# First inverse steps of each tile on VectorE, the sample tile's inverse on GpSimd, semaphores cleared by ranges, tails stored ahead of the w_o loads

## The chip, the cores and the metric

The program runs on all 8 cores of one Trainium2 chip, each core with its own share of the output rows. The time is the device time of the slowest core in microseconds. Engines: PE (TensorE), DVE (VectorE), ACT (ScalarE), POOL (GpSimd) and SP (SyncE), which here only issues DMAs; each works through its own instructions in order and waits on semaphores.

## The reference

One inference step of an encoder layer over 16 meta tokens and 2048 prompt tokens, and over a second group of 32 sample tokens. The part that the change touches is the delta rule: the tokens are cut into chunks, and each chunk needs the inverse of a unit lower triangular matrix per head.

```python
proj = hp @ w_in[l]                                   # then short conv + SiLU on q/k/v
kk = jnp.einsum('bhnid,bhnjd->bhnij', k, k)
A = jnp.where(strict, beta[..., :, None] * kk * decay, 0.0)
T = A + jnp.eye(chunk, dtype=A.dtype)
W = lax.linalg.triangular_solve(T, (beta * jnp.exp(G))[..., None] * k, left_side=True, lower=True, unit_diagonal=True)
U = lax.linalg.triangular_solve(T, beta[..., None] * v, left_side=True, lower=True, unit_diagonal=True)
def step(S, xs):                                      # the chunks one after the other
    u = U_c - jnp.einsum('bhck,bhkv->bhcv', W_c, S)
    o = jnp.einsum('bhck,bhkv->bhcv', qd_c, S) + jnp.einsum('bhij,bhjv->bhiv', qk_c, u)
    S = gt_c[..., None, None] * S + jnp.einsum('bhck,bhcv->bhkv', kd_c, u)
# beside it: sliding-window attention with sinks; then
h = layer_norm(DEEP_ALPHA * h + mix @ w_o, ln1_g, ln1_b)
f = jnp.square(jax.nn.relu(h @ w_ff1)) @ w_ff2
return layer_norm(DEEP_ALPHA * h + f, ln2_g, ln2_b)
```

Further outputs are the last state of each group and the last three rows ahead of the convolution (the "tails").

## The kernel before

Three stages follow one another, each a block of its own with a barrier and a clearing of its semaphores at its end: `keys_stage` (names a_), which every core runs over all 2080 rows, since the state runs through all of them; `own_stage` (b_), attention and w_o for the core's own rows; `mlp_stage` (c_). Names with k_ are buffers kept from the first stage for the second.

**The first stage** cuts the frame into 18 tiles of 128 rows: tile 0 holds the meta tokens, tiles 1 to 16 the prompt, tile 17 (`SAMPLE`) the sample. It runs in 22 periods p = 0 to 21; in each, PE has three or four column units of h @ w_in (fp32 as three products, L183 to L185), and between their parts stand the steps of several tiles at once. On DVE in period p these are, in this order: scale the values of tile p-4 (L1142), transpose the inverse of tile p-5 (`turn_even`, L1147), a convolution (L1072), copies of pair rows (L1153, L1160), the triangular matrix of tile p-3 (`decayed_keys`, L1132), the residue of tile p-5 (L1170 to L1177), the new values u (L1184), the new state (L1191), and last the low part of the turned activations (`low`, L1052). The code of this order is `period(p)` and, for the last four, `own_period(p)`, where the splitting of w_in's own columns (`own_weights_low`, L1056) stands too.

**The inverse of a tile** takes a way of its own. In period p tile f = p-3 gets its matrix from DVE; ACT stores it to DRAM (`to_lanes`, L1557) and SP loads it back (`load_lanes`, L621, L623), one of the tile's 32 small blocks per partition and this four times over, so that each of four groups of partitions has a share of the columns. There the 32x32 inverse is built in 31 steps j = 0 to 30; a step is a product (L1682) and a sum (L1684), each waiting for the one ahead of it, over (j//4 + 1) x (31-j) elements. POOL does this (`inverses`), tile after tile, as each tile's lanes are there. SP stores the result and loads it in its place (`store_inverses` L632, `load_inverses` L643), four DMAs each; DVE's L1147 in period f+5 reads it, and PE's `pair_rows` (L825) waits for that. PE's `turn_keys` (L790) stands ahead of `pair_rows`, and waits for L1142.

The lanes lie in two buffers by the parity of the tile. The sample tile is outside this: in the last period, DVE itself does its 31 steps (`last_inverses`, L1209 and L1211), in five pieces between its other work; SP's `store_last_inverses` (L513) and `load_last_inverses` (L519) bring them in place for PE's `last_solve` (L899). POOL's last work in the stage is adding the window's mask to the attention bias (L1692).

**SP in the last period** loads the bias, three rows of w_o and the first attention rows, then has the two calls for the sample's inverse, then stores the last plain columns (L589), waits for the last product, loads four more rows of w_o (L709, 512 KB each), stores the tails (L711), waits until they have landed, and stores the two states (L714, L716).

**Between stages** four engines clear a quarter of the semaphores each, one semaphore at a time.

Of the kernel before, what the change touches and what calls it, by code (L numbers as in the profile page):

```python
# [19 lines left out]
ALU = mybir.AluOpType  # L20
# [52 lines left out]
SAMPLE, LAST_STEPS = TILES - 1, 2 * (SMALL - 1)  # L73
# [83 lines left out]
def clear_semaphores(nc, sems):  # L157

    with nc.Block() as block:
        @block.sync  # L160
        def _(sp):
            for sem in sems[0::4]:
                sp.sem_clear(sem)

        @block.scalar
        def _(act):
            for sem in sems[1::4]:
                act.sem_clear(sem)

        @block.vector  # L170
        def _(dve):
            for sem in sems[2::4]:
                dve.sem_clear(sem)

        @block.tensor
        def _(pe):
            for sem in sems[3::4]:
                pe.sem_clear(sem)
# [38 lines left out]
def keys_stage(nc, ctx, io, stored, state, e_cum, kept):  # L217
# [43 lines left out]
    lane_t = m.sb("lane_t", [P, 80])  # L261
    rn, u = m.sb("rn", [P, HEADS, HD]), m.sb("u", [P, HEADS, HD])
# [10 lines left out]
    last_term = pre[:, 0, 0:80]  # L273
# [11 lines left out]
    k_norms beta_done kd_done kk_full at_done v_turned v_done at_out lanes_in0 lanes_in1 lane_steps nn_out  # L285
    nn_in even_turned r_full r_copied x_full x_done ks_full rn_first rn_done y_head_full y_head_copied low_full
    low_done y_full u_done s_scaled snew_full state_done masks_copied rel_full rel_copied rel_out skew_out
    bias_in sample_in last_steps last_ks last_rn_first last_rn last_nn_out last_nn_in last_y last_u last_scaled last_snew
# [150 lines left out]
    def lane_steps(t, j=SMALL - 1):  # L439

        return 2 * ((SMALL - 1) * t + j - EMPTY)

    def lane_step(t, j):

        w, n = SMALL - 1 - j, j // SHARES + 1
        shape = [P, n, w]
        term = lane_t[:, 0:n * w].rearrange("l (c r) -> l c r", r=w)
# [8 lines left out]
    def _(sp):  # L456
# [51 lines left out]
        def store_last_inverses():  # L508

            sp.wait_ge(s["last_steps"], LAST_STEPS)  # L510
# [150 lines left out]
        for p in range(PERIODS + OWN_PERIODS):  # L661
# [27 lines left out]
            if p == PERIODS + 3:  # L689
                load_first_bias()  # L690
                load_first_rows()
                store_last_inverses()
                load_last_inverses()
# [10 lines left out]
        for g in products(PERIODS + OWN_PERIODS - 1):  # L704
            if g in PLAIN:
                store_plain(g)
# [3 lines left out]
        sp.wait_ge(s["conv_done"], len(CONVS))  # L710
        sp.dma_start(io["conv_tails"], tails[:, :, :, :]).then_inc(stored["tails_out"], 16)  # L711
# [305 lines left out]
    def _(dve):  # L1017
# [180 lines left out]
        def last_inverses(first, end):  # L1198

            if first == 0:  # L1200
                dve.wait_ge(s["lanes_in1"], by(SAMPLE // 2, LANES_IN))
                dve.wait_ge(s["conv_done"], len(CONVS))
            for j in range(first, end):
                w, n = SMALL - 1 - j, j // SHARES + 1
                term = last_term[:, 0:n * w].rearrange("l (c r) -> l c r", r=w)
                _, here, left, right = lane_step(SAMPLE, j)
                if j:
                    dve.wait_ge(s["last_steps"], 2 * j)
                dve.tensor_tensor(term, left, right, ALU.mult).then_inc(s["last_steps"], 1)  # L1209
                dve.wait_ge(s["last_steps"], 2 * j + 1)  # L1210
                dve.tensor_tensor(here, here, term, ALU.add).then_inc(s["last_steps"], 1)  # L1211
# [30 lines left out]
        def period(p):  # L1242
# [39 lines left out]
            for i in SPLITS.get(p, ()):  # L1282
                own_weights_low(i)

        def own_period(p):
# [7 lines left out]
            if last:  # L1293
                last_inverses(0, 9)
            copy_pair_rows(t)
            if last:
                last_inverses(9, 14)
# [5 lines left out]
            if last:  # L1303
                last_inverses(14, 19)
# [4 lines left out]
            if last:  # L1309
                last_inverses(19, 25)  # L1310
# [5 lines left out]
            if last:  # L1316
                last_inverses(25, SMALL - 1)
# [3 lines left out]
            if last:  # L1321
                last_residue()
            new_state(t)
            for i in splits[2:]:
                own_weights_low(i)
# [344 lines left out]
    def _(pool):  # L1670
# [1124 lines left out]
```

## Time and profile before

| | us |
|---|---|
| median of 3 runs (lowest, highest) | 958.21 (950.17, 977.66) |
| profiled execution | 955.23 |
| its span (core 3; all cores 938.2 to 953.1) | 953.1 |
| first stage, to the last DVE instruction | 0 to 613.4 |
| second stage, from its first product | 624.5 |
| third stage, from its first load | 733.2 |
| DVE busy in the span | 601.6 (63%) |
| POOL busy in the span | 404.0 (42%) |
| PE busy in the span | 806.0 (85%) |

The profiled execution took 955.23 us, 2.1 us more than the span from its first to its last instruction. The shares are averages over stages with different limits: POOL's 404 us lie nearly all between 116 and 573 us, where it is busy in most of each slice.

### The profile page before, as it was taken

Reading aid. Unit: us, or ns where it says so; the run is one execution under the profiler, and the core shown is the slowest. Engines: PE = TensorE matmul, PEld = TensorE weight load, DVE = VectorE, ACT = ScalarE, POOL = GpSimd, SP = SyncE. Lnnn points to the kernel's source line nnn. Section 1 sums busy time; section 2 is a strip of 40 time slices with the busy share of each in tenths; the row PEclk is TensorE's granted clock in tenths of the full one; section 3 lists DMA queues with packets and bytes.
Section 4 is the critical chain, followed back from the end, with each engine's and each line's share of the span. In section 5 each row is a group of like instructions: output and inputs, shape, how many; then the busy total and the mean of one; then the engine's idle time right before and its main releaser. Section 6 shows DMA issues by size and latency. Waiting matters only on the chain. (4 is left out here: it accounts for less than half of the span.)

```text
span 953.1 us, 19673 instructions; the slowest of 8 cores (938.2 to 953.1 us)
## 1 busy us (share of the span) xinstructions
PE 806.0 (85%) x7102; PEld 725.4 (76%) x7102; DVE 601.6 (63%) x1326; ACT 466.7 (49%) x1301; POOL 404.0 (42%) x1044
## 2 busy tenths in 40 slices
PE   1576988999999999998989997549994999999994
PEld 0565777888888778877878886448762899999993
DVE  5755666778778877864767666536553566655554
ACT  3464774675566566655554550045331454543331
POOL 0621157878878878887788780152000000000000
PEclk9976997999899999999999797757997788899998
DMA  5614434342443443436455445360001855565531
GB/s 165 191 35 117 127 91 124 102 111 76 114 116 83 111 105 88 106 84 155 104 147 158 113 126 180 112 188 13 1 34 55 285 159 173 160 188 180 179 92 46
DMA packets 129834, 114.22 MB, mean 120 GB/s; under 512 B 69293, under 2 KB 111957, under 8 KB 129738
## 3 DMA queue, kind: packets, MB, share of 16 engines
q1 hardware_dynamic: 110154, 110.60, 40.6%
q10 hardware_dynamic: 19584, 2.36, 1.7%
q8 instruction: 57, 0.93, 0.4%
q14 instruction: 39, 0.32, 0.1%
HBM read 93.28 MB, written 21.48 MB: 120 GB/s over the span
## 5 line engine op out<-in xcount | busy, mean ns | idle before, releaser
L1682 POOL TENSOR_TENSOR a_lane_t<-a_lane_a,a_lane_n 128x60 f32<-128x60 f32 (+24 forms) x511 | 178.9, 350 | 100.9 <-DMA a_lane_a<-scratch_at_lanes 61.2
L183 PE MATMUL a_product<-a_h_hi,a_w_hi 128*128 128x384 f32 (+4 forms) x544 | 199.8, 367 | 5.4 <-ACT a_row L1439 3.8
L1684 POOL TENSOR_TENSOR a_lane_n<-a_lane_n,a_lane_t 128x60 f32<-128x60 f32 (+24 forms) x511 | 177.2, 347 | 40.0
L184 PE MATMUL a_product<-a_h_lo,a_w_hi 128*128 128x384 f32 (+4 forms) x544 | 182.2, 335 | 0.0
L185 PE MATMUL a_product<-a_h_hi,a_w_lo 128*128 128x384 f32 (+4 forms) x544 | 181.8, 334 | 0.0
L183 PEld LDWEIGHTS a_product<-a_h_hi,a_w_hi 128*128 128x128 f32 x544 | 110.5, 203 | 16.2 <-ACT a_row L1439 4.5
L2596 DVE TENSOR_TENSOR c_w_lo<-c_raw,c_w_hi 128x1024 fp32r<-128x1024 f32 x64 | 78.4, 1225 | 64.0 <-ACT c_w_hi L2541 64.0
L184 PEld LDWEIGHTS a_product<-a_h_lo,a_w_hi 128*128 128x128 f32 x544 | 111.6, 205 | 0.1
L185 PEld LDWEIGHTS a_product<-a_h_hi,a_w_lo 128*128 128x128 f32 x544 | 111.1, 204 | 0.1
L1072 DVE SCALAR_TENSOR_TENSOR a_row<-a_pre,a_taps,a_row 128x384 f32<-128x384 f32 (+2 forms) x156 | 93.9, 604 | 10.3 <-ACT a_row L1439 6.1
L2541 ACT ACTIVATE c_w_hi<-c_raw 128x1024 fp32r<-128x1024 f32 x64 | 67.4, 1054 | 44.5 <-PE c_product L185 39.5
L183 PE MATMUL c_product<-h_t_hi,c_w_hi 128*128 128x260 f32 x256 | 77.7, 304 | 0.0
L185 PE MATMUL c_product<-h_t_hi,c_w_lo 128*128 128x260 f32 x256 | 77.6, 303 | 0.0
L184 PE MATMUL c_product<-h_t_lo,c_w_hi 128*128 128x260 f32 x256 | 77.6, 303 | 0.0
L183 PE MATMUL c_product<-c_mid_hi,c_w_hi 128*128 128x260 f32 x256 | 72.9, 285 | 0.0
L185 PE MATMUL c_product<-c_mid_hi,c_w_lo 128*128 128x260 f32 x256 | 72.3, 283 | 0.0
L184 PE MATMUL c_product<-c_mid_lo,c_w_hi 128*128 128x260 f32 x256 | 72.1, 282 | 0.0
L1403 ACT ACTIVATE a_h_hi<-a_turn 128x512 fp32r<-128x512 f32 (+2 forms) x36 | 20.1, 560 | 105.5 <-PE a_turn L750 105.4
L183 PEld LDWEIGHTS c_product<-h_t_hi,c_w_hi 128*128 128x128 f32 x256 | 55.4, 216 | 1.7 <-issue 1.7
L184 PEld LDWEIGHTS c_product<-h_t_lo,c_w_hi 128*128 128x128 f32 x256 | 55.4, 216 | 0.0
L185 PEld LDWEIGHTS c_product<-h_t_hi,c_w_lo 128*128 128x128 f32 x256 | 55.4, 216 | 0.0
L750 PE MATMUL a_turn<-k_masks,a_x 128*128 128x128 f32 (+1 forms) x136 | 25.2, 315 | 27.6 <-DVE a_x L1045 16.8
(282 smaller groups left out, 1710.3 us busy)
## 6 DMA issues: line engine op xcount, KB each, us to landing
c_raw<-in_w_ff SPq DMA_DIRECT2D x64, 512.0 KB, 3.6
a_lane_a<-scratch_at_lanes SPq DMA_DIRECT2D x72, 128.0 KB, 3.1
a_x<-in_x SPq DMA_DIRECT2D x16, 512.0 KB, 4.3
a_own_landed<-in_w_own SPq DMA_DIRECT2D x10, 512.0 KB, 5.4
a_raw<-in_w_kv SPq DMA_DIRECT2D x9, 512.0 KB, 8.0
k_kc<-scratch_proj SPq DMA_DIRECT2D x18, 256.0 KB, 4.0
a_vc<-scratch_proj SPq DMA_DIRECT2D x18, 256.0 KB, 3.5
scratch_proj<-a_row SPq DMA_DIRECT2D x8, 576.0 KB, 3.5
```

The lines of the kernel that those rows point to most:

```text
L183: pe.matmul(out, w_hi, x_hi, start=first, stop=False)
L184: pe.matmul(out, w_hi, x_lo, start=False, stop=False)
L185: return pe.matmul(out, w_lo, x_hi, start=False, stop=last)
L750: last = pe.transpose(turn_bank[:, k * P:k * P + w], x_of(t)[:, j * P:j * P + P], ident[0:w, 0:w])
L1072: last = dve.scalar_tensor_tensor(out, pre[:, p, k:k + n], taps[:, un, k:k + 1], out, ALU.mult, ALU.add)
L1403: act.activation(h_hi[:, 4 * half:4 * half + 4, at_col:at_col + w], heads4(turn_bank)[:, :, 0:w], ACT.Copy).then_inc(s["hi_done"], 1)
L1682: pool.tensor_tensor(term, left, right, ALU.mult).then_inc(s["lane_steps"], 1)
L1684: pool.tensor_tensor(here, here, term, ALU.add).then_inc(s["lane_steps"], 1)
L2541: act.activation(w_hi[:, n % SPLIT, :, :], raw[:, n % STAGED, :, :], ACT.Copy).then_inc(s["w_hi_done"], 1)
L2596: dve.tensor_tensor(w_lo[:, n % SPLIT, :, :], raw[:, n % STAGED, :, :], w_hi[:, n % SPLIT, :, :].bitcast(F32), ALU.subtract).then_inc(s["w ...
```

## The change

Four edits. (1) For every tile from 1 on the first five steps of the inverse (`FIRST_STEPS = 5`) are done by DVE, with a term buffer of its own, at the end of period f+3; POOL waits for them by the semaphore `lane_started` and does steps 5 to 30. (2) The sample tile goes the same way: its steps leave DVE's last period, five of them are done at the end of period 20, and POOL does the rest after tile 16 and ahead of the bias. SP's store and load of that inverse come after the plain stores of two of the last three units instead of ahead of all of them. (3) `clear_semaphores` sorts the numbers and clears each unbroken run by one instruction, on SP alone. (4) The tails are stored ahead of the first attention rows of the second stage, and so ahead of the last four w_o loads.

```diff
-SAMPLE, LAST_STEPS = TILES - 1, 2 * (SMALL - 1)
+SAMPLE, FIRST_STEPS = TILES - 1, 5
...
+    nums = sorted(sem.num for sem in sems)
+    runs = [[nums[0], nums[0] + 1]]
+    for num in nums[1:]:
+        if num == runs[-1][1]:
+            runs[-1][1] = num + 1
+        else:
+            runs.append([num, num + 1])
     with nc.Block() as block:
         @block.sync
         def _(sp):
-            for sem in sems[0::4]:
-                sp.sem_clear(sem)
-
-        @block.scalar
...
+            for first, end in runs:
+                sp.sem_clear(range(first, end))
...
+    lane_first = m.sb("lane_first", [P, 56])
...
-        return 2 * ((SMALL - 1) * t + j - EMPTY)
+        if t == 0:
+            return 2 * (j - EMPTY)
+        return 2 * (SMALL - 1 - EMPTY + (SMALL - 1 - FIRST_STEPS) * (t - 1) + j - FIRST_STEPS)
...
             if p == PERIODS + 3:
                 load_first_bias()
+                sp.wait_ge(s["conv_done"], len(CONVS))
+                sp.dma_start(io["conv_tails"], tails[:, :, :, :]).then_inc(stored["tails_out"], 16)
                 load_first_rows()
-                store_last_inverses()
-                load_last_inverses()
...
-        for g in products(PERIODS + OWN_PERIODS - 1):
-            if g in PLAIN:
-                store_plain(g)
+        *sooner, latest = products(PERIODS + OWN_PERIODS - 1)
+        for g in sooner:
+            store_plain(g)
+        store_last_inverses()
+        load_last_inverses()
+        store_plain(latest)
...
-        sp.wait_ge(s["conv_done"], len(CONVS))
-        sp.dma_start(io["conv_tails"], tails[:, :, :, :]).then_inc(stored["tails_out"], 16)
...
-        def last_inverses(first, end):
...
+        def first_inverse_steps(t):
+
+            dve.wait_ge(s[f"lanes_in{t % 2}"], by(t // 2, LANES_IN))
+            for j in range(FIRST_STEPS):
+                term, here, left, right = lane_step(t, j, lane_first)
+                if lane_started(t, j):
+                    dve.wait_ge(s["lane_started"], lane_started(t, j))
+                dve.tensor_tensor(term, left, right, ALU.mult).then_inc(s["lane_started"], 1)
+                dve.wait_ge(s["lane_started"], lane_started(t, j) + 1)
+                dve.tensor_tensor(here, here, term, ALU.add).then_inc(s["lane_started"], 1)
...
+            if f:
+                first_inverse_steps(f)
...
             new_state(t)
+            if f is not None:
+                first_inverse_steps(f)
             for i in splits[2:]:
                 own_weights_low(i)
...
             pool.wait_ge(s[f"lanes_in{t % 2}"], by(t // 2, LANES_IN))
-            for j in range(0 if t else EMPTY, SMALL - 1):
+            if t:
+                pool.wait_ge(s["lane_started"], lane_started(t))
+            for j in range(FIRST_STEPS if t else EMPTY, SMALL - 1):
...
+        inverses(SAMPLE)
         pool.wait_ge(s["bias_in"], 32)
```

On DVE, at the border of two periods in the middle of the first stage, there stood before the new state, the low part, the values of the next period, and the transpose of the inverse:

```order
L1191 TENSOR_TENSOR s_state<-s_state,a_one 128x256
L1052 TENSOR_TENSOR a_h_lo<-a_turn,a_h_hi 128x4x128
L1142 TENSOR_TENSOR a_v_120<-a_inv,a_k_length 128x256 x2
L1147 STREAM_TRANSPOSE a_nn_even<-a_nn_116 128x256
L1072 SCALAR_TENSOR_TENSOR a_row<-a_pre,a_taps,a_row 128x384 x3
```

In the changed kernel the same place, from the low part on, is (a_lane_first is DVE's term buffer, a_lane_n the inverse that is being built; the lines are one less in number):

```order
L1051 TENSOR_TENSOR a_h_lo<-a_turn,a_h_hi 128x4x128
L1204 TENSOR_TENSOR a_lane_first<-a_lane_a,a_lane_n 128x31
L1206 TENSOR_TENSOR a_lane_n<-a_lane_n,a_lane_first 128x31
L1204 TENSOR_TENSOR a_lane_first<-a_lane_a,a_lane_n 128x30
L1206 TENSOR_TENSOR a_lane_n<-a_lane_n,a_lane_first 128x30
L1204 TENSOR_TENSOR a_lane_first<-a_lane_a,a_lane_n 128x29
L1206 TENSOR_TENSOR a_lane_n<-a_lane_n,a_lane_first 128x29
L1204 TENSOR_TENSOR a_lane_first<-a_lane_a,a_lane_n 128x28
L1206 TENSOR_TENSOR a_lane_n<-a_lane_n,a_lane_first 128x28
L1204 TENSOR_TENSOR a_lane_first<-a_lane_a,a_lane_n 128x54
L1206 TENSOR_TENSOR a_lane_n<-a_lane_n,a_lane_first 128x2x27
L1141 TENSOR_TENSOR a_v_122<-a_inv,a_k_length 128x256 x2
```

Ten instructions have come in, between the low part and the scaling of the values (L1141).

On SP, the end of the first stage before, from the sample's inverse to the clears:

```order
L513 DMA scratch_nn_lanes<-a_lane_n 8x8x32 x4
L519 DMA a_nn_116<-scratch_nn_lanes 32x8x32
L589 DMA scratch_proj<-a_shift 128x288
L589 DMA scratch_proj<-a_first_plain 128x288 x2
L709 DMA k_staged_72<-in_w_o 128x1024
L709 DMA k_staged_73<-in_w_o 128x1024
L709 DMA k_staged_74<-in_w_o 128x1024
L709 DMA k_staged_75<-in_w_o 128x1024
L711 DMA out_conv_tails<-a_tails 128x72
L714 DMA out_state_prompt<-k_prompt_state 128x256
L716 DMA out_state_sample<-k_sample_state 128x256
```

and in the changed kernel:

```order
L587 DMA scratch_proj<-a_shift 128x288
L587 DMA scratch_proj<-a_first_plain 128x288
L511 DMA scratch_nn_lanes<-a_lane_n 8x8x32 x4
L517 DMA a_nn_116<-scratch_nn_lanes 32x8x32
L587 DMA scratch_proj<-a_first_plain 128x288
L710 DMA k_staged_72<-in_w_o 128x1024
L710 DMA k_staged_73<-in_w_o 128x1024
L710 DMA k_staged_74<-in_w_o 128x1024
L710 DMA k_staged_75<-in_w_o 128x1024
L713 DMA out_state_prompt<-k_prompt_state 128x256
L715 DMA out_state_sample<-k_sample_state 128x256
```

The tails are gone from this place (they now stand ahead of the loads of the first attention rows), and of the plain stores two stand ahead of the sample's inverse. The clears behind it are one instruction where there were 28.

## Rows read from the trace of the kernel before

**Rows 1.** Waits of DVE at L1147 (total us, times), the instructions of one line.
```profile
  DMA a_nn<-scratch_nn_lanes: 37.6, 13
```
**Rows 2.** Waits of POOL: engine, line, releaser, total us, times, longest.
```profile
POOL a_lane_t L1682 <- DMA a_lane_a<-scratch_at_lanes: 61.2, 10, 40.1
```
**Rows 3.** Timeline of POOL: start us, us busy, line, tiles, [idle before <-releaser].
```profile
136.66 0.24 POOL L1682 TENSOR_TENSOR a_lane_t<-a_lane_a,a_lane_n 128x31 f32<-128x31 f32 x1 [6.79 <-DMA a_lane_a<-scratch_at_lanes]
...
303.22 0.24 POOL L1682 TENSOR_TENSOR a_lane_t<-a_lane_a,a_lane_n 128x31 f32<-128x31 f32 x1
...
306.78 0.28 POOL L1682 TENSOR_TENSOR a_lane_t<-a_lane_a,a_lane_n 128x52 f32<-128x52 f32 x1
...
330.00 0.21 POOL L1684 TENSOR_TENSOR a_lane_n<-a_lane_n,a_lane_t 128x8 f32<-128x8 f32 x1
330.54 0.24 POOL L1682 TENSOR_TENSOR a_lane_t<-a_lane_a,a_lane_n 128x31 f32<-128x31 f32 x1 [0.33 <-DMA a_lane_a<-scratch_at_lanes]
...
572.58 0.21 POOL L1684 TENSOR_TENSOR a_lane_n<-a_lane_n,a_lane_t 128x8 f32<-128x8 f32 x1
```
**Rows 4.** Timeline of SP: the store and the load of one tile's inverse.
```profile
330.24 1.79 SPq L632 DMA_DIRECT2D scratch_nn_lanes<-a_lane_n  x4
334.86 1.83 SPq L643 DMA_DIRECT2D a_nn<-scratch_nn_lanes  x4
```
**Rows 5.** Timeline of DVE: first and last L1147 of sixteen, and one period between.
```profile
173.05 0.44 DVE L1147 STREAM_TRANSPOSE a_nn_even<-a_nn 128x256 f32<-128x256 f32 x1
...
310.54 0.45 DVE L1147 STREAM_TRANSPOSE a_nn_even<-a_nn 128x256 f32<-128x256 f32 x1 [2.33 <-DMA a_nn<-scratch_nn_lanes]
...
334.34 0.69 DVE L1052 TENSOR_TENSOR a_h_lo<-a_turn,a_h_hi 128x512 fp32r<-128x512 f32 x1 [0.44 <-ACT a_h_hi L1403]
335.21 0.75 DVE L1142 TENSOR_TENSOR a_v<-a_inv,a_k_length 128x256 f32<-128x256 f32 x2 [0.17 <-PE a_inv L803]
338.11 0.45 DVE L1147 STREAM_TRANSPOSE a_nn_even<-a_nn 128x256 f32<-128x256 f32 x1 [2.15 <-DMA a_nn<-scratch_nn_lanes]
...
581.49 0.45 DVE L1147 STREAM_TRANSPOSE a_nn_even<-a_nn 128x256 f32<-128x256 f32 x1 [2.99 <-DMA a_nn<-scratch_nn_lanes]
```
**Rows 6.** Timeline of PE in the same stretch.
```profile
336.16 0.66 PE L790 MATMUL a_inv<-k_masks,k_kc 128*128 128x128 f32 x4
338.61 0.57 PE L825 MATMUL a_one<-a_nn_even,a_at 32*32 32x32 f32 x24 [0.20 <-DVE a_nn_even L1147]
```
**Rows 7.** Timeline of DVE in the last period: the sample tile's inverse and the end.
```profile
581.86 0.15 DVE L1209 TENSOR_TENSOR a_pre<-a_lane_a,a_lane_n 128x31 f32<-128x31 f32 x1
...
584.11 0.21 DVE L1209 TENSOR_TENSOR a_pre<-a_lane_a,a_lane_n 128x52 f32<-128x52 f32 x1
...
596.04 4.58 DVE L1211 TENSOR_TENSOR a_lane_n<-a_lane_n,a_pre 128x60 f32<-128x60 f32 x1
...
605.29 0.17 DVE L1211 TENSOR_TENSOR a_lane_n<-a_lane_n,a_pre 128x8 f32<-128x8 f32 x1
...
612.95 0.42 DVE L1234 TENSOR_TENSOR k_sample_state<-k_sample_state,a_fr 128x256 f32<-128x256 f32 x1 [0.72 <-PE a_fr L908]
```
**Rows 8.** Timeline of POOL and of PE in the last period.
```profile
596.01 4.54 POOL L1692 TENSOR_TENSOR k_bias<-k_bias,k_window 128x2048 f32<-128x2048 f32 x1 [23.21 <-DMA k_window<-in_window]
...
602.88 1.96 PE L867 MATMUL a_one<-a_rn,a_nn 64*64 64x64 f32 x16 [3.33 <-DVE a_rn L1177]
610.11 1.07 PE L899 MATMUL a_turn<-k_sample_rn,a_nn 32*32 32x64 f32 x16 [0.52 <-DMA a_nn<-scratch_nn_lanes]
```
**Rows 9.** Timeline of SP at the end of the first stage.
```profile
612.16 0.50 SPq L711 DMA_DIRECT2D out_conv_tails<-a_tails  x1
619.46 0.34 SPq L714 DMA_DIRECT2D out_state_prompt<-k_prompt_state  x1
```
**Rows 10.** PE's clears of L178 in three stretches: ns min/median/max, first to last start.
```profile
L178 PEldq EVENT_SEMAPHORE_RANGE_CLEAR  x28: 56/56/63, 620.9 to 624.1; - x28
...
L178 PEldq EVENT_SEMAPHORE_RANGE_CLEAR  x15: 56/56/56, 731.2 to 732.8; - x15
...
L178 PEldq EVENT_SEMAPHORE_RANGE_CLEAR  x9: 56/56/56, 951.5 to 952.8; - x9
```
**Rows 11.** Timeline of PE: the first product of the second stage.
```profile
624.54 2.08 PE L1860 MATMUL b_prod<-k_q,k_kc 64*128 64x128 f32 x16 [11.63 <-PEq L159]
```

More of the change, by code:

```diff
@@ L161, in _ @@
         def _(sp):
-            for sem in sems[0::4]:
-                sp.sem_clear(sem)
-        @block.scalar
[L166 to L178, printed above, removed]
+            for first, end in runs:
+                sp.sem_clear(range(first, end))
 def three_products(pe, out, w_hi, w_lo, x_hi, x_lo, first, last):
@@ L272, in keys_stage @@
     rel = u[0:HEADS, :, :].rearrange("p h c -> p (h c)")[:, 0:REL]
-    last_term = pre[:, 0, 0:80]
     banks = [m.ps(f"product{p}") for p in range(2)]
@@ L284, in keys_stage @@
     gate_in_done kc_in0 kc_in1 kc_in2 vc_in gate_full gates_copied cum_full cum_copied gb_full decay_done end_copied gate_exps k_turned k_summed k_logged
-    k_norms beta_done kd_done kk_full at_done v_turned v_done at_out lanes_in0 lanes_in1 lane_steps nn_out
+    k_norms beta_done kd_done kk_full at_done v_turned v_done at_out lanes_in0 lanes_in1 lane_steps lane_started nn_out
     nn_in even_turned r_full r_copied x_full x_done ks_full rn_first rn_done y_head_full y_head_copied low_full
     low_done y_full u_done s_scaled snew_full state_done masks_copied rel_full rel_copied rel_out skew_out
-    bias_in sample_in last_steps last_ks last_rn_first last_rn last_nn_out last_nn_in last_y last_u last_scaled last_snew
+    bias_in sample_in last_ks last_rn_first last_rn last_nn_out last_nn_in last_y last_u last_scaled last_snew
     last_state""".split()
@@ L439, in lane_steps, with lane_started, lane_step @@
     def lane_steps(t, j=SMALL - 1):
-        return 2 * ((SMALL - 1) * t + j - EMPTY)
-    def lane_step(t, j):
+        if t == 0:
+            return 2 * (j - EMPTY)
+        return 2 * (SMALL - 1 - EMPTY + (SMALL - 1 - FIRST_STEPS) * (t - 1) + j - FIRST_STEPS)
+    def lane_started(t, j=FIRST_STEPS):
+        return 2 * (FIRST_STEPS * (t - 1) + j)
+    def lane_step(t, j, room=lane_t):
         w, n = SMALL - 1 - j, j // SHARES + 1
         shape = [P, n, w]
-        term = lane_t[:, 0:n * w].rearrange("l (c r) -> l c r", r=w)
+        term = room[:, 0:n * w].rearrange("l (c r) -> l c r", r=w)
         here = lane_n[:, t % 2, 0:n, j + 1:SMALL]
@@ L508, in store_last_inverses @@
         def store_last_inverses():
-            sp.wait_ge(s["last_steps"], LAST_STEPS)
+            sp.wait_ge(s["lane_steps"], lane_steps(SAMPLE))
             columns = io["nn_lanes"][1].rearrange("(c q) l r -> q l c r", q=SHARES)
@@ L1196, in copy_relative @@
             dve.tensor_scalar(rel, one1[0:HEADS, 0:REL], float(HD ** 0.5), None, ALU.mult).then_inc(s["rel_copied"], 1)
-        def last_inverses(first, end):
[L1200 to L1211, printed above, removed]
+        def first_inverse_steps(t):
[7 more added lines that the diff above has]
+                dve.tensor_tensor(here, here, term, ALU.add).then_inc(s["lane_started"], 1)
         def last_residue():
@@ L1292, in own_period @@
             slot(p - 1, 2)
-            if last:
-                last_inverses(0, 9)
             copy_pair_rows(t)
-            if last:
-                last_inverses(9, 14)
             place_pair(t)
@@ L1302, in own_period @@
                 left_keys(f)
-            if last:
-                last_inverses(14, 19)
             residue(t)
@@ L1309, in own_period @@
             if last:
-                last_inverses(19, 25)
+                last_residue()
             take_over(t)
@@ L1315, in own_period @@
                 copy_gates(ahead)
-            if last:
-                last_inverses(25, SMALL - 1)
             update(t)
@@ L1320, in own_period @@
                 copy_sums(ahead)
-            if last:
-                last_residue()
             new_state(t)
+            if f is not None:
+                first_inverse_steps(f)
             for i in splits[2:]:
```

## The prediction

> **What bounds the kernel now.** I read the clock and span of the cores first, then the waits by engine, then the timelines of POOL, SP, DVE and PE over one period. The third stage is PE without a gap and the change leaves it alone, so everything turns on the first stage and the borders between stages.
>
> In the waits, DVE stands at its transpose L1147 for 37.6 us in 13 of 17 tiles, for the inverse coming back from DRAM [rows 1]. POOL waits for lanes only 61.2 us in ten times, 40.1 of them before its first tile [rows 2]. Its tiles 1 to 16 run from 136.66 to 572.79 [rows 3], less 61.2 - 40.1 - 6.8 = 14.3 us of waits: 421.8 / 16 = **26.4 us a tile**. The transposes of tiles 1 and 16 are 408.4 us apart [rows 5], 15 periods of **27.2 us**. So POOL is busy nearly all of each period, and a reader will think it is the bound.
>
> It is half of it. What closes is a loop over two periods. Tile f's matrix is made in period f+3, its inverse is needed at the transpose of period f+5. Take the period that starts with the transpose at 310.54 [rows 5]: its DVE work ends at 334.34 + 0.69 = 335.03, R = **24.5 us** after the transpose. POOL starts the tile of that period at 330.54, as its lanes land [rows 3], **4.5 us ahead** of that end. Then come 26.4 us of steps, then the way back: tile 7 ended on POOL at 330.21 and its transpose began at 338.11, **7.9 us** [rows 3 to 5], with the store issued at once and the load 4.6 us later. Sum: 24.5 - 4.5 + 26.4 + 7.9 = 54.3 for two periods, 27.15 for one, against 27.2 measured. The loop is the period. PE is the next limit close under it: at the transposes it waits only 0.20 us where DVE waits 2.15 [rows 5, 6].
>
> **The change, part by part.**
>
> *Steps taken from POOL.* The first five steps of tile 7 took 306.78 - 303.22 = 3.56 us on POOL [rows 3], so 26.4 - 3.6 = 22.8 us stay.
>
> *Steps given to DVE.* The same five shapes on DVE took 584.11 - 581.86 = **2.25 us** for ten instructions [rows 7]. They stand at the end of the period, behind the low part. That is the point of this change: POOL's start is no longer the landing of the lanes, 4.5 us ahead of the period's end, but the period's end plus 2.25 us. POOL's part of the tile is 3.6 us shorter and begins 6.7 us later. The loop is now 24.5 + 2.25 + 22.8 + 7.9 = 57.45 for two periods: **28.7 us a period**, 1.5 more. Over 15 periods that is +22.5 us.
>
> Nor do the ten instructions fill DVE's wait for free. Scaling of the values (L1142) comes behind them, and PE's L790 waits for it: it began at 336.16, 0.2 us after L1142 ended at 335.96 [rows 5, 6]. So PE, in order, stands some 2.1 us at L790 in each period. It gets part of this back at later waits for DVE. For the loop above I count nothing more, since DVE would stand at the transpose anyway.
>
> At the start of the stage the period of tile 0 is not bound by inverses; its end moves by the 2.25 us, so +2.3 for the transpose of tile 1. Together **+25 us** up to the last transpose. Bounds: if the way back or POOL's steps turn out shorter, the floor is DVE's own period, 24.5 + 2.25 + 0.17 + 0.75 = 27.7, or +0.5 a period, +8 in all. Upwards, half a microsecond more on POOL and half on the way back give 29.2 a period, +32. I take 25, since each term is read off a row.
>
> *The last period.* It lasts from 581.49 to 612.95 + 0.42, 31.9 us. In it DVE does 62 instructions of the sample's inverse, and one of them stands 4.58 us while POOL adds the bias, 4.54 us from 596.01 [rows 7, 8]; PE then waits 3.33 us at L867 [rows 8]. Without them PE saves that wait and about 1 us of lesser ones: **-4.4 us**, between 0 and -8. The sample's inverse must be there in time: POOL starts it at the end of period 20, about 1 us ahead of the last transpose, ends 21.8 us behind it, and from the last step to PE's L899 it took 610.11 - 605.46 = 4.65 us [rows 7, 8]; so 26.5 us behind the transpose, just inside the 27.5 left. That is the low end's condition: any more and it becomes the end of the stage. SP has two plain stores ahead of it, whose units are done by then.
>
> *Tails.* Before, SP issues them at 612.16 behind four loads of w_o and goes on at 619.46 [rows 9], 6.1 us after DVE's end at 613.37. Now they have landed long before, and SP stores the last state about 0.1 us after DVE's end: **-6.2 us**. If the loads of w_o were late for ACT in the second stage, up to 2 us of this would come back; they are issued no later relative to the end of the stage.
>
> *Clears.* PE's 28 clears run from 620.9 to 624.1 and the first product comes at 624.54 [rows 10, 11]. One clear on SP takes one pitch, about 0.1 us: -3.3 us. At the second border 15 clears, -1.7; at the end 9 in two groups, -1.0. Together **-6.0 us**.
>
> *POOL's order.* The bias follows the sample's inverse, so it runs from about 22 to 26.5 us behind the last transpose. A DVE instruction with both inputs in SBUF met it before and lost 4.5 us [rows 7, 8]; now the ones at risk are the scaling of the state and the sample's residue, neither of which is last. I count 0.
>
> The Trainium skill (SBUF — State Buffer, on the shared port pair) says that VectorE and GpSimd share one pair of ports as an exclusive lock, and that the one which starts second blocks for the whole instruction. The 4.58 us row agrees. By that rule a further 4.5 us would be lost if the bias hit the sample's final steps; the sum would then be 4.5 us higher.
>
> **Sum**, on the profiled execution's 955.2 us: + 25 - 4.4 - 6.2 - 6.0 = 963.6; some tenths come off where single periods are bound by PE and not by the loop, so **963 us**. The profiled execution stands 3 us under the median of 958.2, within which runs of this kernel differ anyway; I don't correct for it. The change is then slower by 0.5%, which counts as no change: about 2% is what a measurement of this kernel can tell.
>
> **Rivals.**
>
> *A. The longer loop, as above: 963 us.* For it: every term has its row, and the same sum gives the period before to 0.1 us. Chance 0.57.
>
> *B. DVE's own period is the limit.* If the way back takes less than 7 us and POOL meets less of DVE's work, nothing waits for the inverse and the period is 27.7: 955.2 + 8 - 16.6 = 947 us. For it: the way back is DMA latency with no floor shown. Against: DVE waited for the inverse in 13 of 17 tiles. Chance 0.23.
>
> *C. POOL was the bound and nothing else.* Then the period falls with POOL's tile until PE binds it: PE stands idle about 1.5 us of a period, so 25.7, and 15 x -1.5 = -22: 955.2 - 22 - 16.6 = 917 us; half of that gain gives 928. It needs POOL to start before DVE's period ends, which the new wait excludes. Against: 330.54 is ahead of 335.03 [rows 3, 5]. Chance 0.07.
>
> *D. Slower by more than 2%: the two engines meet on every tile.* Its place is the end of each period: in periods 18 to 20 the ten DVE steps are followed by splits of own weights, 1.2 us each, while POOL starts its steps; and POOL, starting 6.7 us later, now lies under other DVE work with two SBUF inputs. If this costs POOL 2 us a tile and the way back rises by 1 us, two periods take 60.5, one 30.2: +3.0 x 15 + 2.3 = +47, or 955 + 47 - 16.6 = 986 us. From +36 us in the stage on (29.5 a period) it is over 2%. Chance 0.13. The Trainium skill's rule above is what would do it.
>
> **The numbers.** The predicted time is A's, 963. The range takes in B and A's upper bound (+32 instead of +25, and the tails' 2 us), and a part of D: 944 to 977; outside lie C and most of D, 0.2. Faster by over 2% (under 939) is C and a corner of B: 0.09. Slower by over 2% (over 977): 0.14. The rest, 0.77, is no change.
>
> **What would show it.** In the changed kernel: POOL's first product of a tile released by DVE, not by a DMA, some 2.3 us behind the low part; POOL some 22.8 us a tile with gaps of 5 to 6 us; transposes of tiles 1 and 16 some 430 us apart; PE waiting about 2 us at `turn_keys` for the values; between the first stage's last DVE instruction and the second's first product about 1.5 us instead of 11.2. Transposes under 410 us apart would sink A; a gap over 4 us at the border would sink the terms for tails and clears. The prediction is wrong as a whole if POOL still starts as the lanes land.

## The result, and the profile after

The changed kernel took 960.08 us (median of 20 runs, 954.7 to 983.32) against 953.18 us of the kernel before (median of 20, 948.45 to 989.82); the ratio is **1.0059, 95% interval 1.0033 to 1.0084**. That is 5.6 us more on 953, where the sum gave 963 against 955.2 of the profiled execution, 7.8 more. Some executions of either kernel are slower by some per cent, with a lower granted clock on the cores of one die; the ratio rests on the others alone and is therefore smaller than the ratio of the two medians. The profiled execution of the changed kernel took 958.44 us, its slowest core (core 2) spans 956.7.

| mean over the 8 cores, us | before | after | forecast of the difference |
|---|---|---|---|
| transpose of tile 1 behind that of tile 0 | 29.1 | 31.2 | +2.3 |
| one period, tiles 1 to 16 | 27.15 | **28.67** | +1.5 |
| last transpose to the start of DVE's last instruction of the stage | 32.1 | 25.4 | -4.4 |
| from there to the second stage's first product | 10.7 | 1.8 | -9.5 |
| second stage, to the first load of the third | 109.0 | 107.1 | -1.7 |
| third stage | 215.7 | 209.5 | -1.0 |

So a small difference in the total is made of two large ones that cancel: the first stage is longer by 25 us from the first transpose to the last (26 with the 1.5 us by which the first came later), and all that stands behind it is shorter by 24, of which some 5 in the third stage are not the change's (last section). The core means count from each core's own start, and the first transpose already scatters by several us from core to core; differences under 2 us in one row of the table are not to be read, but for the second row, which is a mean over 15 periods of 8 cores (27.0 to 27.4 before, 28.1 to 28.9 after).

First the waits by engine after (columns: engine, tile, line, releaser, total us, times, longest; the lines of the file moved by one to nine, so L1146 is L1147 of before and L789 is L790):

```profile
POOL a_lane_t L1673 <- DVE a_lane_n L1206: 118.0, 17, 18.8
PE a_inv L789 <- DVE a_v L1141: 31.7, 16, 3.8
DVE a_nn_even L1146 <- DMA a_nn<-scratch_nn_lanes: 21.5, 14, 3.5
```

Before, POOL waited for lanes ten times at this line [rows 2]; now it waits in all 17 tiles for DVE's last first step (L1206). PE has a new wait of 31.7 us in 16 tiles at L789. DVE's wait for the inverse has shrunk from 37.6 to 21.5 us [rows 1] though the period grew, since the ten instructions stand in it. Who waits less has gained nothing here. These are core 2's waits, tile 0's included. In the mean of the cores DVE waits for the inverse at 10 or 11 of the transposes of tiles 1 to 16, 16.4 us in all (before 12, 30.0 us); at the others the inverse was there when DVE came.

TensorE's side of the same: between the transposes of tiles 1 and 16 PE is idle 3.2 us a period instead of 2.1, and the mean granted clock is 0.946 instead of 0.966 (means of the cores). So the longer period holds more waiting and more work at the lower level of 1.2 GHz; whether the clock adds to the loop or only fills its gaps no run here separates.

One period after. DVE at the end of a period and at the next transposes (columns as in [rows 5]):

```profile
320.22 0.69 DVE L1051 TENSOR_TENSOR a_h_lo<-a_turn,a_h_hi 128x512 fp32r<-128x512 f32 x1 [0.45 <-ACT a_h_hi L1392]
320.82 0.18 DVE L1204 TENSOR_TENSOR a_lane_first<-a_lane_a,a_lane_n 128x31 f32<-128x31 f32 x1
...
322.86 0.21 DVE L1206 TENSOR_TENSOR a_lane_n<-a_lane_n,a_lane_first 128x54 f32<-128x54 f32 x1
322.99 0.75 DVE L1141 TENSOR_TENSOR a_v<-a_inv,a_k_length 128x256 f32<-128x256 f32 x2
325.17 0.45 DVE L1146 STREAM_TRANSPOSE a_nn_even<-a_nn 128x256 f32<-128x256 f32 x1 [1.43 <-DMA a_nn<-scratch_nn_lanes]
...
355.45 0.45 DVE L1146 STREAM_TRANSPOSE a_nn_even<-a_nn 128x256 f32<-128x256 f32 x1 [2.83 <-DMA a_nn<-scratch_nn_lanes]
```

POOL's tile between them, to the first row of the next tile, and PE's new wait:

```profile
323.21 0.27 POOL L1673 TENSOR_TENSOR a_lane_t<-a_lane_a,a_lane_n 128x52 f32<-128x52 f32 x1 [4.32 <-DVE a_lane_n L1206]
...
346.58 0.21 POOL L1675 TENSOR_TENSOR a_lane_n<-a_lane_n,a_lane_t 128x8 f32<-128x8 f32 x1
352.09 0.28 POOL L1673 TENSOR_TENSOR a_lane_t<-a_lane_a,a_lane_n 128x52 f32<-128x52 f32 x1 [5.30 <-DVE a_lane_n L1206]
```

```profile
323.88 0.63 PE L789 MATMUL a_inv<-k_masks,k_kc 128*128 128x128 f32 x4 [1.79 <-DVE a_v L1141]
```

```profile
346.81 1.80 SPq L630 DMA_DIRECT2D scratch_nn_lanes<-a_lane_n  x4
352.16 1.78 SPq L641 DMA_DIRECT2D a_nn<-scratch_nn_lanes  x4
```

The loop can be read off these rows. From the transpose at 325.17 to POOL's next start at 352.09 is 26.9 us, against 24.5 + 2.25 = 26.75 forecast. POOL's tile lasts 346.79 - 323.21 = 23.6 here and 22.7 in the mean of tiles 1 to 16, against 22.8. The way back is 355.45 - 346.79 = 8.7 us here, 6.3 in the tile before, and 7.9 was taken. Then POOL stands 5.3 us, with nothing to do until DVE is through. This period, 30.3 us, is one of the longer ones. Over two periods the terms with the mean tile and the way back of the forecast are 26.9 + 22.7 + 7.9 = 57.5, or 28.7 for one. The means over all cores are 27.1 for the start (from tile 3 on), 22.7 for the tile and 7.9 for the way back. That these three add up to two periods is no proof by itself, since each begins where the one ahead of it ends; the proof is that POOL's start is released by DVE in all 17 tiles, and what happens below when that start is moved.

The exit of the first stage. DVE, POOL and PE, then SP:

```profile
613.58 0.45 DVE L1146 STREAM_TRANSPOSE a_nn_even<-a_nn 128x256 f32<-128x256 f32 x1 [3.08 <-DMA a_nn<-scratch_nn_lanes]
...
630.80 2.92 DVE L1184 TENSOR_TENSOR k_prompt_state<-k_second_state,a_e_end 128x256 f32<-128x256 f32 x1
...
638.25 0.42 DVE L1229 TENSOR_TENSOR k_sample_state<-k_sample_state,a_fr 128x256 f32<-128x256 f32 x1 [1.36 <-PE a_fr L907]
```

```profile
608.83 1.13 POOL L1673 TENSOR_TENSOR a_lane_t<-a_lane_a,a_lane_n 128x52 f32<-128x52 f32 x1 [2.76 <-DVE a_lane_n L1206]
...
628.58 0.21 POOL L1675 TENSOR_TENSOR a_lane_n<-a_lane_n,a_lane_t 128x8 f32<-128x8 f32 x1
628.91 4.53 POOL L1684 TENSOR_TENSOR k_bias<-k_bias,k_window 128x2048 f32<-128x2048 f32 x1
```

```profile
634.76 1.07 PE L898 MATMUL a_turn<-k_sample_rn,a_nn 32*32 32x64 f32 x16 [1.94 <-DMA a_nn<-scratch_nn_lanes]
...
640.10 1.22 PE L1852 MATMUL b_prod<-k_q,k_kc 64*128 64x128 f32 x8 [1.89 <-PEq L166]
```

```profile
616.65 0.65 SPq L690 DMA_DIRECT2D out_conv_tails<-a_tails  x1
...
628.81 1.34 SPq L511 DMA_DIRECT2D scratch_nn_lanes<-a_lane_n  x4
...
638.69 0.34 SPq L715 DMA_DIRECT2D out_state_sample<-k_sample_state  x1
```

The last state is stored at 638.69, 0.02 us behind DVE's end, and the first product comes 1.4 us later: the gap of 11.2 us [rows 7, 11] is gone. The sample's inverse leaves POOL at 628.79, 15.2 us behind the transpose and not the 21.8 of the forecast, for POOL had begun it at 608.83, 4.8 us ahead of the transpose where the forecast had 1, and did it in 20.0 us. PE's L898 is still released by the DMA that brings this inverse back, after 1.94 us: here the sample's way is the last wait but one of the stage. On core 6 this wait is 4.74 us, on the six others under 0.6.

### The profile page after: what moved, and what is told of

The parts are those of the page before. It is cut to its first block and busy times, and to the rows that moved or that the text cites. A ratio compares the mean times of both kernels' runs of the same rounds, so it can differ in the third digit from the quotient of the medians.

```text
span 956.7 us, 19479 instructions; the slowest of 8 cores (939.7 to 956.7 us)
## 1 busy us (share of the span) xinstructions
PE 803.9 (84%) x7102; PEld 722.6 (76%) x7102; DVE 619.1 (65%) x1434; ACT 466.6 (49%) x1301; POOL 372.5 (39%) x936
## 5 line engine op out<-in xcount | busy, mean ns | idle before, releaser
L1673 POOL TENSOR_TENSOR a_lane_t<-a_lane_a,a_lane_n 128x75 f32<-128x75 f32 (+12 forms) x457 | 161.2, 353 | 193.6 <-DVE a_lane_n L1206 118.0
L175 PE MATMUL a_product<-a_h_hi,a_w_hi 128*128 128x384 f32 (+4 forms) x544 | 202.5, 372 | 5.1 <-ACT a_row L1428 3.6
L177 PE MATMUL a_product<-a_h_hi,a_w_lo 128*128 128x384 f32 (+4 forms) x544 | 184.4, 339 | 0.0
L1675 POOL TENSOR_TENSOR a_lane_n<-a_lane_n,a_lane_t 128x75 f32<-128x75 f32 (+12 forms) x457 | 163.4, 357 | 35.8
L177 PE MATMUL c_product<-h_t_hi,c_w_lo 128*128 128x260 f32 x256 | 72.9, 285 | 0.0
L175 PE MATMUL c_product<-h_t_hi,c_w_hi 128*128 128x260 f32 x256 | 72.9, 285 | 0.0
L176 PE MATMUL c_product<-h_t_lo,c_w_hi 128*128 128x260 f32 x256 | 72.8, 284 | 0.0
L175 PEld LDWEIGHTS c_product<-h_t_hi,c_w_hi 128*128 128x128 f32 x256 | 48.9, 191 | 1.7 <-issue 1.7
L177 PEld LDWEIGHTS c_product<-h_t_hi,c_w_lo 128*128 128x128 f32 x256 | 48.8, 191 | 0.0
L176 PEld LDWEIGHTS c_product<-h_t_lo,c_w_hi 128*128 128x128 f32 x256 | 48.8, 191 | 0.0
```

The lines of the kernel that those rows point to most:

```text
L175: pe.matmul(out, w_hi, x_hi, start=first, stop=False)
L176: pe.matmul(out, w_hi, x_lo, start=False, stop=False)
L177: return pe.matmul(out, w_lo, x_hi, start=False, stop=last)
```

## The experiments

All of them keep the computation whole. Ratios are to the kernel before, run beside it; periods and other parts are means over the 8 cores of one profiled execution each. In the diffs "..." marks lines that are left out.

**The first steps taken back.** The changed kernel with POOL doing all 31 steps:

```diff
-SAMPLE, FIRST_STEPS = TILES - 1, 5
+SAMPLE, FIRST_STEPS = TILES - 1, 0
...
-            if f:
-                first_inverse_steps(f)
...
-            if f is not None:
-                first_inverse_steps(f)
...
-            if t:
-                pool.wait_ge(s["lane_started"], lane_started(t))
```

> The changed kernel with the first five steps of each tile back on POOL; the sample's inverse (all 31 steps now on POOL), the clears and the tails stay as changed. Theory A (the loop over two periods got longer because POOL may start a tile only after the end of DVE's period): the period goes back to 27.2 us, 25 us less than changed, and the exits keep their gain: ratio to the kernel before 0.982 (0.978 to 0.986). Rival B (the first stage is slower for another reason, the sample's inverse or the new order on SP): the stage stays at 28.8 us a period, ratio 1.005.

Measured: **0.9809 [0.9737, 0.9881]**, 942.97 us. Period 27.16 us, as before; last period 27.3, border (from the start of the stage's last DVE instruction to the second stage's first product) 1.8. POOL and the end of DVE's period (core 4):

```profile
319.74 0.24 POOL L1667 TENSOR_TENSOR a_lane_t<-a_lane_a,a_lane_n 128x31 f32<-128x31 f32 x1
```

```profile
323.72 0.69 DVE L1051 TENSOR_TENSOR a_h_lo<-a_turn,a_h_hi 128x512 fp32r<-128x512 f32 x1 [0.45 <-ACT a_h_hi L1388]
```

POOL begins 4.7 us ahead of DVE's end at 324.41, as before (4.5). The other three parts of the change are worth 1.9% together, and the first steps of each tile take them all away and some more.

**Two steps instead of five.** The rival of the expectation, there called C (it is not the C of the prediction), says that what costs is the work added to DVE, so that two steps cost less than five; theory A says that two cost more, since POOL's start is gated all the same while its tile gets shorter by less.

```diff
-SAMPLE, FIRST_STEPS = TILES - 1, 5
+SAMPLE, FIRST_STEPS = TILES - 1, 2
```

> The changed kernel with 2 instead of 5 steps on DVE, at the same place. DVE's share falls from 2.25 to 0.86 us, POOL's rises from 22.8 to 25.1 us. Theory A: POOL still starts only behind the period's end, so two periods take 24.5 + 0.86 + 25.1 + 7.9 = 58.4, one 29.2 us: 5 to 7 us slower than the changed kernel, ratio to before 1.012. Rival C (what costs is the work added to DVE and PE's wait for the values behind it, one for one): 1.4 us less in each of 15 periods, 21 us faster than changed, ratio 0.984.

Measured: **1.008 [1.0038, 1.0123]**, 970.29 us, period 29.28. Fewer steps moved, and the period is longer than with five (28.67), as theory A's 29.2 has it; the rival's ratio of 0.984 lies far outside. By the ratios alone the two kernels can't be told apart (1.0059 against 1.008, where 1.012 was expected). Waits of this kernel (core 7):

```profile
POOL a_lane_t L1673 <- DVE a_lane_n L1206: 97.8, 15, 17.7
DVE a_nn_even L1146 <- DMA a_nn<-scratch_nn_lanes: 50.5, 11, 7.1
PE a_inv L789 <- DVE a_v L1141: 10.0, 14, 2.3
```

DVE waits for the inverse 50.5 us instead of 21.5, and PE waits at L789 only 10.0 instead of 31.7. In the mean of the cores the first is 47 us against 16 in tiles 1 to 16, the second 9.7 against 31.5. This excludes that the new wait at L789 sets the price: it fell by two thirds and the period rose. What both kernels share is the gate on POOL.

**The first steps alone.** The kernel before, with only the first edit for tiles 1 to 16; the sample tile, the clears and the tails as before:

```diff
-SAMPLE, LAST_STEPS = TILES - 1, 2 * (SMALL - 1)
+SAMPLE, LAST_STEPS, FIRST_STEPS = TILES - 1, 2 * (SMALL - 1), 5
...
+            if f:
+                first_inverse_steps(f)
...
+            if f is not None and f < SAMPLE:
+                first_inverse_steps(f)
...
-            for j in range(0 if t else EMPTY, SMALL - 1):
+            if t:
+                pool.wait_ge(s["lane_started"], lane_started(t))
+            for j in range(FIRST_STEPS if t else EMPTY, SMALL - 1):
```

> The kernel before with nothing but the first five steps of tiles 1 to 16 on DVE at the period's end. Theory A: 25 us slower than before, ratio 1.026 (1.015 to 1.035), with the period at 28.7 us and the borders of the stages as before. Rival B: ratio 1.000 to 1.005.

Measured: **1.0256 [1.0179, 1.0332]**, 986.9 us, period 28.86, with 1.026 and 28.7 expected. The part that costs and the three that gain multiply to the whole, 1.0256 x 0.9809 = 1.0060 against 1.0059; with intervals of 0.8% to either side this shows no interplay between them and can't exclude a small one.

**The same five steps, earlier.** In the changed kernel they are moved from the end of DVE's period to behind `update`, ahead of `copy_sums`:

```diff
             if t is not None:
                 update(t)
+            if f:
+                first_inverse_steps(f)
...
-            if f:
-                first_inverse_steps(f)
...
             update(t)
+            if f is not None:
+                first_inverse_steps(f)
             if ahead is not None:
                 copy_sums(ahead)
             new_state(t)
-            if f is not None:
-                first_inverse_steps(f)
```

> The changed kernel with DVE's five steps moved from the end of the period to behind the new values u, some 4 us earlier, about where the lanes land and where DVE waits 1.15 us for PE. Theory A: POOL starts 3.9 us earlier relative to the period's end, DVE's period grows by the part of 2.25 us that the wait does not cover, 1.1: two periods 22.8 + 22.8 + 7.9 = 53.5, one 26.8 to 27.3 us, some 22 to 28 us faster than changed, ratio 0.98. Rival C (the added work costs wherever it stands): as the changed kernel, 1.005.

Measured: **0.9801 [0.9731, 0.9871]**, 942.48 us, period 27.38 (26.8 to 27.3 expected). Same instructions, same number on each engine, some 2.6% less time than the changed kernel: 1.0059 against 0.9801. What costs is where the steps stand. Its waits (core 6):

```profile
POOL a_lane_t L1673 <- DVE a_lane_n L1206: 104.1, 17, 19.1
DVE a_nn_even L1146 <- DMA a_nn<-scratch_nn_lanes: 18.4, 11, 4.0
PE a_inv L802 <- DVE a_cum L1098: 14.4, 9, 5.4
```

POOL still waits for DVE in all 17 tiles, 104 us of it. The sum of an engine's waits did not tell the two kernels apart; only their place in the loop does. But nothing is won against POOL doing all the steps. PE now waits for `cum`, which stands behind the ten instructions, 11 to 16 us on each core; with POOL doing all the steps it has no such wait.

**The clears alone**, on the kernel before:

```diff
-            for sem in sems[0::4]:
-                sp.sem_clear(sem)
...
+            for first, end in runs:
+                sp.sem_clear(range(first, end))
```

The lines left out are the making of `runs`, as in the change, and the clears on the three other engines, which go.

> The kernel before with the clears of the semaphores by ranges on SyncE alone, nothing else of the change. My sum has -3.3 us at the first border, -1.7 at the second, -1.0 at the end: 6.0 us less, ratio 0.9937, between the first stage's last instruction and the second stage's first product some 7 us instead of 10.7. Rival: SyncE reaches the clears late (it stands behind the tails' chain), so the clears of PE were hidden and nothing is gained, ratio 1.000.

Measured: **0.9961 [0.9926, 0.9995]** (0.9937 expected). The border took 7.5 us in the mean instead of 10.7, so -3.2 (forecast -3.3); the second stage is 1.3 us shorter (forecast 1.7). What is left in the border is the tails (core 7):

```profile
618.25 0.46 SPq L703 DMA_DIRECT2D out_conv_tails<-a_tails  x1
624.93 0.34 SPq L706 DMA_DIRECT2D out_state_prompt<-k_prompt_state  x1
```

**The tails alone**, on the kernel before:

```diff
                 load_first_bias()
+                sp.wait_ge(s["conv_done"], len(CONVS))
+                sp.dma_start(io["conv_tails"], tails[:, :, :, :]).then_inc(stored["tails_out"], 16)
                 load_first_rows()
...
-        sp.wait_ge(s["conv_done"], len(CONVS))
-        sp.dma_start(io["conv_tails"], tails[:, :, :, :]).then_inc(stored["tails_out"], 16)
```

> The kernel before with the store of the conv tails moved ahead of the first rows, nothing else of the change. My sum has 6.2 us less, ratio 0.9935, and SyncE stores the last state some 0.1 us behind DVE's end. Rival: PE's 28 clears and the tails' wait lie beside each other, so that only about 3 us go, ratio 0.997.

Measured: **0.9942 [0.9908, 0.9977]**. The border is 5.1 us instead of 10.7: -5.6 (forecast -6.2). SP and DVE (core 3):

```profile
618.20 0.34 SPq L716 DMA_DIRECT2D out_state_sample<-k_sample_state  x1
```

```profile
622.81 0.06 DVE L2208 MEMSET b_consts<- 128x1 f32 x1 [4.63 <-PEq L159]
```

SP stores 0.03 us behind DVE's end at 618.17, and what keeps DVE then, 4.63 us behind PE's queue, is the clears. The two terms stand one behind the other and add: 3.2 + 5.6 = 8.8, and the changed kernel has 10.7 - 1.8 = 8.9. The rival that they lie beside each other falls.

**The sample's inverse on POOL alone**, on the kernel before, all 31 steps:

```diff
-            if last:
-                last_inverses(0, 9)
...
+        inverses(SAMPLE)
         pool.wait_ge(s["bias_in"], 32)
```

The four other calls of `last_inverses` go too, and SP's store and load of the inverse stand behind two plain stores, as in the changed kernel.

> The kernel before with the sample tile's inverse on GpSimd (all 31 steps), with clears and tails as before and no first steps on VectorE. My sum has 4.4 us less in the last period (31.9 to 27.5 us), between 0 and 8; the means over the cores of the changed kernel say 6.7. Theory: ratio 0.993 to 0.995, with the last period 26 to 28 us. Rival: with five more steps on GpSimd than in the changed kernel (3.6 us later) the sample's inverse is what ends the stage, and the last period is as long as before, ratio 1.000.

Measured: **0.9941 [0.9901, 0.9981]**. The last period is 26.1 us in the mean instead of 32.1, so -6.0; the border is 8.7 instead of 10.7, for which no separate run was made. SP's store and PE's use of the inverse (core 7), and the same use on core 5:

```profile
606.42 1.89 SPq L519 DMA_DIRECT2D scratch_nn_lanes<-a_lane_n  x4
```

```profile
613.98 1.08 PE L906 MATMUL a_turn<-k_sample_rn,a_nn 32*32 32x64 f32 x16
```

```profile
604.81 1.91 PE L906 MATMUL a_turn<-k_sample_rn,a_nn 32*32 32x64 f32 x16 [7.17 <-DMA a_nn<-scratch_nn_lanes]
```

On cores 7 and 2 PE's L906 has no wait before it. On the six others it waits 2.2 to 7.2 us for the inverse, so the rival is half right: with all 31 steps on POOL the sample's inverse does hold the end of the stage on most cores, and the gain is there all the same. The kernel with the first steps taken back shows the same, 3.4 to 7.6 us on seven cores.

The three single parts give 0.9961 x 0.9942 x 0.9941 = 0.9845; together they measured 0.9809 [0.9737, 0.9881].

**One issue off the loop.** With POOL doing all steps, SP's load of the identity lanes is issued ahead of the wait for the stored matrix:

```diff
-            sp.wait_ge(s["at_out"], by(t, 16 * BLOCKS32))
             if t >= 2:
                 sp.wait_ge(s["nn_out"], by(t - 2, LANE_LOADS))
             sp.dma_start(lane_n[:, t % 2, :, :], io["lane_one"]).then_inc(s[f"lanes_in{t % 2}"], 16)
+            sp.wait_ge(s["at_out"], by(t, 16 * BLOCKS32))
```

> The changed kernel without first steps on VectorE (as e1_no_first), and SyncE issues the load of the identity lanes ahead of its wait for the stored matrix instead of behind it. One issue, 0.4 us, goes off the way from the matrix to GpSimd's first step. By the two-period loop that is 0.2 us a period, 3 us in all, so ratio 0.978 against 0.981 of e1_no_first. Rival: the period is bound by DVE and PE where e1 stands, so that nothing moves, 0.981.

Measured: **0.9786 [0.9739, 0.9834]**, 930.93 us, period 27.03 against 27.16: 0.13 us a period, where the loop says 0.2. The direction agrees, and 0.978 was expected; but the ratios of the two kernels, which ran on different chips, overlap too far to confirm it.

**The same with the five steps in the middle.** The two edits, of the steps placed earlier and of the issue off the loop, in one kernel.

> e4_first_mid (five first steps on VectorE, behind the update of the state instead of at the period's end) with SyncE's load of the identity lanes ahead of the wait for the matrix, as in e8_early_ones. If in e4 the loop of two periods still ends the period, the 0.4 us come off it: 3 us in all, 0.977, level with e8 or a little under. If in e4 the period has become that of VectorE and TensorE, which the 11 waits of 18.4 us (against 14 of 40.1 in e1) and TensorE's nine waits of 14.4 us for cum at L802 speak for, nothing moves: 0.980, and e8 stays the best version.

Measured: **0.9731 [0.9676, 0.9785]**, 932.79 us, the best version run here; its interval overlaps that of the one before. It lies below both values that were expected, 0.977 and 0.980, though the first is inside the interval. Period 26.95 against 27.38: 0.43 us, twice what one issue of 0.4 us over two periods gives. So VectorE and TensorE did not bind the period there, or not alone. The traces say where the rest is: POOL starts 0.2 us sooner behind the transpose, as expected, and the way back is 8.3 instead of 9.3 us, of which the inverse's landing takes 0.8 (8.0 instead of 8.8 us behind POOL's last step) and the issue of its load 0.6 (4.4 instead of 5.0). Why SP comes to that load sooner stays open.

## Why the prediction was right, and which of its steps were not

- **The loop over two periods** carried the forecast, and it held: 28.67 us a period in the mean over the cores against 28.7, +22.8 us over 15 periods against +22.5. Four kernels bear it out: taking the gate away gives the old period (27.16), two steps instead of five give a longer one (29.28; by the same sum 24.5 + 0.9 for four instructions on DVE + (26.4 - 1.6) + 7.9 = 58.1, so 29.05, with 1.6 for the two steps on POOL, 303.22 to 304.80 in the timeline of before), the part alone costs it (28.86), and the same steps ahead of the period's end don't (27.38).
- **Rival B** (DVE's own period, 27.7) is not what happened, but it is near: the cores' mean wait of DVE for the inverse is 1.0 us a period, and 28.67 less 1.0 is 27.7, B's own figure; at five or six of 16 transposes DVE did not wait at all. **Rival C** (POOL alone) is excluded by the result itself: POOL's tile is 22.7 us instead of 26.3 and the period is longer. **Rival D** (collisions beyond those of before) did not come: POOL's tile took 22.7 us, and the 22.8 of the forecast were read where DVE works beside it too. The longest product of POOL took 1.24 us after and 1.34 before. The sample tile's same 52 instructions took 20.0 us, so what stretches a tile on POOL is in both kernels and stayed as it was; no run here isolates it.
- **The wait at L789** came as forecast: 31.7 us in 16 tiles, 2.0 each. As far as the sum of the loop shows it cost nothing more.
- **The start**, +2.1 against +2.3, is no confirmation: the scatter from core to core is larger, 27.3 us between the first two transposes on the core shown before and 35.7 on the one shown after, and the kernel that has no first steps at all has 31.2 in the mean too, as the changed one.
- **The last period** was mis-sized: -4.4 forecast (0 to -8), -6.7 in the mean, -6.0 in the kernel with this part alone, -4.8 with the first steps taken back. The step that failed is "that wait and about 1 us of lesser ones": PE's idle time in the last period fell from 8.8 to 3.3 us in the mean of the cores, 5.6 and not 4.4. In the kernel with this part alone it fell by 3.1 only, and the rest went with the granted clock, from 0.78 to 0.85 in the mean over the last period: PE stood at its level of 1.2 GHz for 14.3 us of it before and for 7.8 there (10.5 in the changed kernel). The forecast had no term for that.
- **The sample's inverse** came in time by luck. The forecast set its 26.5 us behind the transpose against the 27.5 left of the period; but PE needs it at L899, 613.37 - 610.11 = 3.3 us ahead of the period's end [rows 7, 8], so by the same rows it was 2.3 us late. PE, being faster than forecast, came for it still sooner: at 632.82, 19.2 us behind the transpose. What saved it is a second error the other way: POOL was done 15.2 us behind the transpose and not 21.8. It still cost 1.94 us on this core and 4.74 on core 6.
- **Tails and clears** were -6.2 and -3.3 at the first border, measured -5.6 and -3.2.
- **The bias** met a VectorE instruction with both inputs in SBUF, the scaling of the state, which took 2.92 us instead of 0.41. It was not on the path, as counted: the last waits behind it are PE's for the inverse and DVE's for PE. The Trainium skill (SBUF — State Buffer, on the shared port pair) says that the engine which starts second blocks; 630.80 + 2.92 = 633.72 against the bias's end at 628.91 + 4.53 = 633.44 agrees.
- **The third stage** is shorter by 6.2 us where the clears give 1.0. The rest belongs to the profiled execution of before and not to the change; see below. The ratio, which rests on many runs of each, hardly contains it: 5.6 us more by the ratio (3.1 to 8.0), 3.2 by the two profiled executions. The forecast of 7.8 lies inside that interval, near its upper end.

## What to carry to other kernels

Where two engines hand a piece of work back and forth across periods, write the loop down as a sum (start gate, work, way back) and see by how much each start is ahead of or behind the end of the other engine's period; moving work to the less busy engine makes it longer if the hand-over then waits for that period's end. In this kernel 3.6 us fewer on POOL and 2.25 us more on DVE cost 1.5 us a period at the end of DVE's queue and 0.2 in its middle. A total that hardly moves can hide a gain of 2% and a loss of 2.5%: build every part of a change alone, since three of these four are worth keeping. And set the time at which a result is ready against the instruction that needs it, not against the end of the stage.

## What the runs showed of the hardware that was not expected

In the profiled execution of the kernel before, six of the eight cores ran part of the third stage, 15 us on two of them and some 85 on the four of the other die, at a granted TensorE clock of 0.81 of full speed, with PE busy without a gap. It is no mean of the two levels of 1.2 and 2.4 GHz seen elsewhere: windows of 3 us inside the stretch read 0.81 too (on core 0 from 778, 790, 800, 810 and 820 us), and the products follow each other evenly, 0.133 us apart where core 6 has 0.120. Cores 6 and 7 of the same execution show nothing of it, nor does any core of the changed kernel (1.00, the level of 2.4 GHz, from 760 to 850 us on all eight). Busy time by stretch (columns: stretch, its length, then busy us and instructions of PE, PEld, DVE, ACT, POOL, then granted clock, DMA share, GB/s); before, cores 0 and 6:

```profile
790.00:820.00 30.00, 30.00 (x227) 30.00 (x226) 18.62 (x30) 15.71 (x28) 0.00 (x0) 0.81 0.49 170
```

```profile
790.00:820.00 30.00, 30.00 (x253) 30.00 (x252) 20.72 (x31) 16.87 (x31) 0.00 (x0) 1.00 0.60 187
```

After, core 0:

```profile
779.00:809.00 30.00, 30.00 (x253) 30.00 (x252) 20.96 (x31) 16.65 (x31) 0.00 (x0) 1.00 0.59 188
```

227 products in place of 253 in the same 30 us, at the same work. The third stage took 215.7 us in the mean of that execution and 209.5 to 211.1 in the ten others (the changed kernel and the nine experiments). A sum made on the span of one profiled execution inherits such a stretch: 5 us in the mean of the cores and some 9 on core 3, whose span of 953.1 the forecast started from. Without them core 6, at 949.3, would have been the slowest, so at most 3.8 us of the 955 were of this kind. Nothing in the waits or the chain shows them, only the granted clock of each core.
